# Gate and value tiles of the first FFN's up projection handled as one pair

## The diff under test

Gate slabs become doubled too. A pair lies in two neighbouring banks, and one ScalarE copy and one VectorE sum of 2 x 212 columns serve both tiles; the taps of both then read `whole_up` in SBUF. The rotation has six banks. The orders of ScalarE and VectorE are rearranged: both tiles' taps run after the sum of their own pair, the middle taps of both ahead of the first taps of both.

```diff
@@ -257,7 +257,7 @@
     sq = z.put("sq", KD * HT)[:].rearrange("p (k n) -> p k n", k=KD)
     vsum, gsum = pair("vsum", LOC), pair("gsum", LOC)
     cb = [pair("cbg", ND), pair("cbv", ND)]
-    whole_up = pair("whole_up", NU)
+    whole_up = [t[:, :].rearrange("p (q n) -> p q n", q=2) for t in pair("whole_up", 2 * NU)]
     NAB = 3
     abuf = [z.put(f"abuf{n}", ND) for n in range(NAB)]
     xn = [t[:, 0:NU] for t in (*vsum, *gsum)]
@@ -375,12 +375,14 @@
         y_bank = lambda b: 2 if b in (NB - 3, NB - 1) else 6
 
 
-        ACC = (0, 1, 2, 4, 5)
+        ACC = (0, 1, 4, 5, 6, 7)
         NACC = len(ACC)
         A_GLU, A_UP, A_DN, A_K = 0, 2 * KD, 2 * KD + 2 * KF, 3 * KD + 2 * KF
         acc_of = lambda a, n: ps[:, ACC[a % NACC], 0:n]
-        doubled = lambda a: a < A_UP or A_DN <= a < A_K or A_UP <= a < A_DN and (a - A_UP) % 2 == 1
+        doubled = lambda a: a < A_K
         beside = lambda a, n: ps[:, ACC[a % NACC], n:2 * n]
+        up_bank = lambda m: ACC[(A_UP + 2 * m) % NACC]
+        up_pair = lambda m, start: ps[:, up_bank(m):up_bank(m) + 2, start:start + NU]
         stat_ps = lambda n: ps[:, 3, 0:n]
 
 
@@ -463,10 +465,8 @@
 
             if A_GLU <= a < A_UP:
                 eng.wait_ge(gate_sum if (a - A_GLU) % 2 else value_sum, (a - A_GLU) // 2 + 1)
-            elif A_UP <= a < A_DN and (a - A_UP) % 2:
+            elif A_UP <= a < A_DN:
                 eng.wait_ge(up_sum, (a - A_UP) // 2 + 1)
-            elif A_UP <= a < A_DN:
-                eng.wait_ge(conv_done, a - A_UP + 1)
             elif A_DN <= a < A_K:
                 eng.wait_ge(dn_added, a - A_DN + 1)
 
@@ -719,23 +719,18 @@
                 eng.wait_ge(xn_done, k + 1)
                 run(xu[:, k, 0, :], xn[k % NXN], ACT.Copy).then_inc(xu_hi, 1)
 
-            def tap(m, q):
-                s = S_UP + 2 * m + q
-                if q:
-                    eng.wait_ge(up_sum, m + 1)
-                else:
-                    eng.wait_ge(slab_used, s + 1)
-                if m >= 2:
-                    eng.wait_ge(act_done, m - 1)
-                src = whole_up[m % 2][:, :] if q else acc_of(A_UP + 2 * m + q, NU)
-                run(cb[q][m % 2][:, :], src[:, PAST:NU], ACT.Copy,
-                    scale=cw[:, 0, PAST, q * KF + m:q * KF + m + 1]).then_inc(tap_done, 1)
-
             def up_beside(m):
                 eng.wait_ge(slab_used, S_UP + 2 * m + 2)
                 if m >= 2:
                     eng.wait_ge(conv_done, 2 * m - 2)
-                run(whole_up[m % 2][:, :], beside(A_UP + 2 * m + 1, NU), ACT.Copy).then_inc(up_low, 1)
+                run(whole_up[m % 2], up_pair(m, NU), ACT.Copy).then_inc(up_low, 1)
+
+            def tap(m, q):
+                eng.wait_ge(up_sum, m + 1)
+                if m >= 2:
+                    eng.wait_ge(act_done, m - 1)
+                run(cb[q][m % 2][:, :], whole_up[m % 2][:, q, PAST:NU], ACT.Copy,
+                    scale=cw[:, 0, PAST, q * KF + m:q * KF + m + 1]).then_inc(tap_done, 1)
 
             def silu(m):
                 eng.wait_ge(conv_done, 2 * m + 1)
@@ -748,17 +743,15 @@
             for m in range(KF):
                 split(S_UP + 2 * m + NSPL)
                 if m >= 1:
-                    tap(m - 1, 1)
-                tap(m, 0)
+                    silu(m - 1)
                 if m >= 2:
                     act_high(m - 2)
+                up_beside(m)
                 split(S_UP + 2 * m + 1 + NSPL)
-                up_beside(m)
-                if m >= 1:
-                    silu(m - 1)
-            tap(KF - 1, 1)
+                tap(m, 0)
+                tap(m, 1)
+            silu(KF - 1)
             act_high(KF - 2)
-            silu(KF - 1)
             act_high(KF - 1)
 
 
@@ -1500,15 +1493,17 @@
                 normal_low(k)
             ahead(S_UP + NSPL - 1)
 
-            def conv(m, q):
-
-                i = 2 * m + q
-                w = lambda t: cw[:, 0, t, q * KF + m:q * KF + m + 1]
-                c, u = cb[q][m % 2][:, :], whole_up[m % 2][:, :] if q else acc_of(A_UP + i, NU)
-                dve.wait_ge(tap_done, i + 1)
-                stt(c, u[:, 1:NU - 1], w(1), c, ALU.mult, ALU.add).then_inc(tap1_added, 1)
-                dve.wait_ge(tap1_added, i + 1)
-                stt(c, u[:, 0:ND], w(0), c, ALU.mult, ALU.add).then_inc(conv_done, 1)
+            def conv(m):
+
+                c = [cb[q][m % 2][:, :] for q in range(2)]
+                u = lambda q, t: whole_up[m % 2][:, q, t:t + ND]
+                w = lambda q, t: cw[:, 0, t, q * KF + m:q * KF + m + 1]
+                for q in range(2):
+                    dve.wait_ge(tap_done, 2 * m + q + 1)
+                    stt(c[q], u(q, 1), w(q, 1), c[q], ALU.mult, ALU.add).then_inc(tap1_added, 1)
+                for q in range(2):
+                    dve.wait_ge(tap1_added, 2 * m + q + 1)
+                    stt(c[q], u(q, 0), w(q, 0), c[q], ALU.mult, ALU.add).then_inc(conv_done, 1)
 
             def gated_act(m):
                 dve.wait_ge(silu_done, m + 1)
@@ -1523,21 +1518,17 @@
 
             def up_whole(m):
                 dve.wait_ge(up_low, m + 1)
-                u = whole_up[m % 2][:, :]
-                tt(u, acc_of(A_UP + 2 * m + 1, NU), u, ALU.add).then_inc(up_sum, 1)
+                tt(whole_up[m % 2], up_pair(m, 0), whole_up[m % 2], ALU.add).then_inc(up_sum, 1)
 
             for m in range(KF):
-                if m >= 1:
-                    conv(m - 1, 1)
-                conv(m, 0)
                 ahead(S_UP + 2 * m + NSPL)
-                up_whole(m)
                 if m >= 1:
                     gated_act(m - 1)
                 if m >= 2:
                     act_low(m - 2)
+                up_whole(m)
                 ahead(S_UP + 2 * m + 1 + NSPL)
-            conv(KF - 1, 1)
+                conv(m)
             gated_act(KF - 1)
             for m in range(KF - 2, KF):
                 act_low(m)
```

## The program it belongs to

```python
def conv_ffn(h, w_up, conv_w, w_down):
    up = h @ w_up                      # 1024 -> 2 x 2816
    up = lax.conv_general_dilated(up, conv_w..., window_strides=(1,),
                                  padding=[(CONV_WIDTH - 1, 0)], ...,
                                  feature_group_count=ch)      # 3 taps, per channel
    gate, val = jnp.split(up, 2, axis=-1)
    return (jax.nn.silu(gate) * val) @ w_down

h = h + conv_ffn(rms_norm(h, ffn_norm[layer]), ...)
```

## Baseline

| | before |
|---|---|
| median of the runs | 473.9 us |
| the profiled execution's own time | 475.21 us |
| its span, slowest core | 473.2 us |
| TensorE matmul busy over the span | 426.7 us (90%) |
| VectorE busy over the span | 320.9 us (68%) |
| ScalarE busy over the span | 233.2 us (49%) |
| in the stretch 210 to 221 us, inside the up projection: TensorE, VectorE, ScalarE busy | 11.00, 10.30, 7.47 us of 11.00 |
| granted TensorE clock in that stretch | 1.00 |

### Profiler output for the unedited kernel

How to read it: one execution, slowest core, us unless ns; L and a number is a source line. 1 busy time by engine, 2 the same in 40 slices (tenths; PEclk the granted TensorE clock), 3 DMA queues, 4 the chain that set the end, 5 groups by cost and what they waited for, 6 DMA issues and landing times.

```text
span 473.2 us, 10624 instructions; the slowest of 8 cores (467.2 to 473.2 us)
## 1 busy us (share of the span) xinstructions
PE 426.7 (90%) x4285; PEld 345.6 (73%) x4285; DVE 320.9 (68%) x700; ACT 233.2 (49%) x472; POOL 25.2 (5%) x25
## 2 busy tenths in 40 slices
PE   0708999979998899999999999999996989999995
PEld 0508988969997799999999999999583433444531
DVE  6879999666886699999999987666139213343411
ACT  1694121257666387767766656556025224333320
POOL 2200455000000000000000000000000000000000
PEclk9958999988999799999999999999997999999999
DMA  8910563549976149777796879767918999999400
GB/s 214 326 45 1 108 121 74 99 57 278 323 226 194 44 151 308 246 258 254 247 304 205 267 235 290 224 218 235 315 79 262 308 349 342 328 338 338 160 1 22
DMA packets 30684, 99.32 MB, mean 210 GB/s; under 512 B 3563, under 2 KB 13101, under 8 KB 25261
## 3 DMA queue, kind: packets, MB, share of 16 engines
q1 hardware_dynamic: 29117, 96.07, 65.8%
q10 hardware_dynamic: 1520, 2.58, 1.7%
HBM read 97.40 MB, written 1.25 MB: 208 GB/s over the span
## 4 chain that ended last, share of the span: by engine, by line
PE 86%; ACT 4%; DVE 4%; DMA 3%; issue 1%; SPq 1%; DVEq 0%; ACTq 0%
PE ps L982 21%; PE ps L1050 12%; PE ps L983 10%; PE ps L884 7%; PE ps L1058 6%; PE ps L984 5%; PE ps L986 5%; PE ps L985 5%; PE ps L1246 4%; DMA u<-uraw 2%; PE ps L938 2%; PE ps L897 2%; PE ps L910 1%; PE ps L1065 1%; SPq L514 1%
## 5 line engine op out<-in xcount | busy, mean ns | idle before, releaser
L663 ACT ACTIVATE w_hi<-raw 128x1024 fp32r<-128x1024 f32 (+1 forms) x88 | 91.2, 1041 | 58.1 <-PE ps L983 32.2
L1445 DVE TENSOR_TENSOR w_lo<-raw,w_hi 128x1024 fp32r<-128x1024 f32 (+1 forms) x88 | 105.0, 1197 | 21.6 <-ACT w_hi L663 21.6
L982 PE MATMUL ps<-xu,w_hi 128*128 128x424 f32 x176 | 56.2, 374 | 0.0
L982 PE MATMUL ps<-act,w_hi 128*128 128x420 f32 x176 | 53.2, 368 | 0.0
L984 PE MATMUL ps<-xu,w_hi 128*128 128x212 f32 x176 | 49.2, 280 | 3.4 <-DVE xu L1494 3.4
L986 PE MATMUL ps<-xu,w_lo 128*128 128x212 f32 x176 | 49.4, 281 | 0.0
L985 PE MATMUL ps<-xu,w_hi 128*128 128x212 f32 x176 | 49.1, 279 | 0.0
L983 PE MATMUL ps<-xu,w_lo 128*128 128x212 f32 x176 | 46.1, 262 | 0.0
L884 PE MATMUL ps<-cst,win_t 128*128 128x128 f32 x256 | 32.5, 288 | 14.6 <-DVE win_t L1375 13.3
L983 PE MATMUL ps<-act,w_lo 128*128 128x210 f32 x176 | 45.5, 259 | 0.0
L884 PEld LDWEIGHTS ps<-cst,win_t 128*128 128x128 f32 x256 | 31.0, 202 | 15.6 <-DVE win_t L1375 13.7
(11 more groups left out here) (319 smaller groups left out, 756.2 us busy)
## 6 DMA issues: line engine op xcount, KB each, us to landing
raw<-w_up SPq DMA_DIRECT2D x44, 512.0 KB, 5.5
raw<-w_glu SPq DMA_DIRECT2D x16, 512.0 KB, 9.2
raw<-w_dn SPq DMA_DIRECT2D x16, 448.0 KB, 4.9
big_act<-w_up SPq DMA_DIRECT2D x7, 1024.0 KB, 12.3
big<-w_up SPq DMA_DIRECT2D x6, 1024.0 KB, 19.7
big_raw<-w_up SPq DMA_DIRECT2D x5, 1024.0 KB, 15.3
big<-w_dn SPq DMA_DIRECT2D x5, 1024.0 KB, 16.0
toep<-kern_scratch SPq DMA_DIRECT2D x64, 64.0 KB, 2.7
```

Of the source, the lines that this page charges most:

```text
L663: run(w_hi[:, s % NSPL, 0:n], raw_of(s), ACT.Copy).then_inc(hi_done, 1)
L982: mm(acc_of(a, 2 * n), hi, x[:, k, :, :].rearrange("p e n -> p (e n)"), start=start, stop=False)
L1445: tt(w_lo[:, s % NSPL, n], raw_of(s)[:, n], f32(w_hi[:, s % NSPL, n]), ALU.subtract).then_inc(lo_done, 1)
```

## Timing with the edit

Change in run time: -1.2%.

The changed kernel took 469.73 us (median of 12 runs, 467.97 at the lowest), and its ratio to the kernel before on the same chip is 0.9881, 95% interval 0.9852 to 0.9909. The runs of before beside it have a median of 475.2 us, so the gain is 5.7 us (4.3 to 7.0). Runs in which some cores were slowed by a lower clock are left out of the ratios and of the 475.2, but not of the 469.73 (469.0 without them); two of the experiments had one run left, which is given alone.

What follows compares the result with a forecast made beforehand. TensorE was taken to bound the up projection: 0.23 us saved on each of 22 pairs gives 5.1 us, counted as 4.8 because the first slabs hide some; 473.9 - 4.8 = 469.1 us, range 467.0 to 473.0.

Steps and rivals of the forecast that it cites:

- TensorE's shorter gate slabs: Up projection: gate slabs in the value form cut each of 22 pairs from 5.13 to 4.90 us, 5.1 us in all.
- The deduction for the first slabs: Start of the up projection: the normalisation feeds the first slabs and hides some gain, so 4.8 us counted instead of 5.1.
- VectorE fits: Up projection: VectorE's work per pair comes to about 4.84 us, just under TensorE's pace of 4.90 us.
- The two price steps: VectorE, per pair: the sum over both tiles adds 0.22 us, the interleaving of taps takes back some 0.25 us.
- VectorE's load in the old kernel: Up projection before the change: VectorE waits only 0.27 us per pair for ScalarE, so works 4.86 of 5.13 us.
- priced a miss: Up projection, strongest opposing case: VectorE waits 0.5 us more, takes 5.35 us a pair, making the kernel 4.8 us slower, 478.7.
- The later stages move forward whole: Stages after the up projection: driven by buffers that TensorE frees, they were expected to start earlier with no loss.

## Looking back

### Why the prediction was right, and where it missed

**The main cause is TensorE's shorter gate slabs.** Predicted: TensorE runs without a gap through the up projection, and a gate slab of 16 matmuls instead of 24 saves 0.23 us, 5.1 us in all. Measured: the slab fell from 2.68 to 2.44 us, and the up projection from 115.2 to 109.6 us. With three matmuls put back for each gate tile, and the banks, pairing and orders of the new kernel left in place, that stage took 115.1 us and the kernel 471.81 us, beside 472.0 for the old kernel. The columns are the same in both forms. In the old gate slab, matmuls of 212 columns and their weight loads start 0.11 us apart, three to a tile, 0.335 us; in the new form a matmul of 424 columns and one of 212 take 0.305 us. The new form loads each high weight tile once and not twice. The runs do not separate a price per matmul from one per weight load. The Trainium skill, page "TensorE: Matmul & The Clock Gate", section "LDWEIGHTS (loading the stationary operand)", puts a weight load at its number of columns over 1.2, in ns; for 128 columns that is an estimate of 107 ns. The spacing of 0.11 us in this trace agrees, but the row of such a load lasts 0.19 us, so loads overlap, and the agreement is no proof.

**The deduction for the first slabs was wrong.** The prediction took 0.3 us off because the normalisation feeds the first slabs and would hide some of the gain. Nothing was hidden: 22 pairs at 0.25 us are 5.5 us, and the stage gained 5.6. At its start TensorE runs at half clock and is itself the slower one: three matmuls took 0.64 us a tile there (before), two take 0.57.

**VectorE fits, with a little more room than was summed.** Its work on a pair was predicted at 4.84 us against TensorE's 4.90; measured 4.74 against 4.88. The two price steps held: the wider sum takes 0.51 us between starts instead of 0.29, and the four convolution taps, now two independent chains by turns, take 1.39 us instead of some 1.65. The step that was off is VectorE's load in the old kernel, put at 4.86 us: it counted the whole 1.22 us of the last operation ahead of VectorE's wait, where another operation would have started after 1.13. With 1.13 the same sum gives 4.75.

**The interleaving was needed, and its price was misjudged.** The prediction wanted VectorE under TensorE's pace and priced a miss as the difference times 22, in the stage. With the two taps of each tile again one behind the other, VectorE needs 5.00 us a pair, and the ratio to the old kernel is 0.998 (0.9962 to 0.9998) instead of 0.9881: the gain is nearly gone. But the up projection does not slow down (109.65 us), since weights are split four slabs ahead. The lag comes due at the next stage: TensorE waits 2.0 us for a weight slab of the down projection and then, on six of eight cores, runs six tiles at half clock, 1.6 us more, so that down and key projection take 65.5 us instead of 61.7. So doubling the gate gives the time, and interleaved taps keep it. The single copy and sum for the pair give nothing measurable: with two of each the ratio was 0.9887.

**"The later stages move forward whole" missed by 1.1 us.** The down projection did (61.7 us in both), the second layer took 134.7 us instead of 133.6. In its attention, TensorE ran at half clock for 10.2 us instead of 6.8 (on seven of eight cores). With the three matmuls put back, 133.55 us returned. Over the 48 cores of six profiles the second layer is the longer, from 132.9 to 135.0 us, the later the clock comes back after that layer's start, from 31.1 to 35.5 us. So the 1.1 us hang on when the clock falls and comes back, and not on the layer's code. Why that moment shifted is open: cores of one profile that began the layer within 1 us of each other differed by 2.1 us, and no run set its start alone.

**The sum.** Predicted 4.8 us faster, 469.1 us; measured 469.73 us, 5.7 us (4.3 to 7.0) below the old kernel's runs beside it. The gain of the up projection was put 0.8 us too low, and the 1.1 us that the second layer gave back was not in the sum; the two misses pull against each other. That the time came so close is in part luck: the prediction subtracted from 473.9 us, the median of two runs, and the runs of the old kernel beside the result had 475.2.

### What to carry to other kernels

Where TensorE is the bound and reads one weight tile for two moving operands, put the operands side by side in one matmul: here 24 matmuls of 212 columns cost 2.68 us and 16 with the same columns 2.44. Before that, count the engine that works off the results, start to start, against TensorE's new pace; a small deficit may not show in that stage at all, but in the first wait of the next. On VectorE, put an independent operation between two that depend on each other: here that saved 0.26 us of 5.00 a pair.

### What was not expected of the hardware

- A wait of one VectorE operation on the one just before it costs 0.12 us (start to start 0.47 instead of 0.35 us, 210 elements a lane); two such waits a pair were worth nearly 1% of the kernel.
- A wait of 2.0 us of TensorE was followed by 3.43 us at half clock on six of eight cores, and the stage took 3.8 us longer; on the other two the clock stayed at full speed, and the same wait cost 2.2 us.
- The same code of the second layer took 132.9 to 135.0 us, by the moment at which TensorE's clock fell and came back in it.
